# Hybrid decoder block on eight cores: one modulation piece less ahead of each period's weight tiles

## The diff under test

In each period SyncE's loop over the pieces stops one piece earlier. The piece left over is issued in the next period, behind that period's weight tiles. A loop behind the last period would issue pieces still left, if there were any. The number of loads, their sizes, their slots and all waits inside `w_load` and `ada_load` are as before.

```
--- before.py
+++ after.py
@@ -556,10 +556,12 @@
                 while t < NM and t - WS < done:
                     w_load(t)
                     t += 1
-                while q < 4 * KT and q - AW < sum(ADA_PIECES[:n + 1]):
+                while q < 4 * KT and q - AW < sum(ADA_PIECES[:n + 1]) - 1:
                     ada_load(q)
                     q += 1
-
+            while q < 4 * KT:
+                ada_load(q)
+                q += 1
 
             w_load(NM)
             w_load(NM + 1)
```

## The computation

```
mod = cond @ w_ada[l] + b_ada[l]
sh_m, sc_m, gt_m, sh_f, sc_f, gt_f = jnp.split(mod[:, None, :], N_MOD, axis=-1)
hn = modulate(rms_norm(h, norm_mix_gain[l]), sh_m, sc_m)
proj = hn @ w_in[l]
```

## The kernel as it stood

| | |
|---|---|
| Runs | median of 3: 597.61 us (595.21 to 602.8) |
| Profiled execution | 595.09 us; span of its slowest core 593.5 us |
| Spans of cores 0 to 7 | 593.5, 583.4, 589.4, 593.0, 581.9, 584.3, 588.7, 587.8 us |
| Mean granted clock, cores 0 to 7 | 0.952, 0.973, 0.967, 0.967, 0.975, 0.967, 0.964, 0.955 |
| TensorE matmul, core 0 | 526.4 us busy (89% of the span) |
| VectorE, ScalarE, GpSimd, core 0 | 381.8, 217.7, 197.2 us busy |
| Loads of `w_in` tiles | 26 of 512 KB, median 5.3 us from issue to landing |
| Loads of `w_ada` pieces | 32 of 512 KB, median 5.0 us |

### Profiler output for the unedited kernel

The page is one execution under the profiler, slowest core; times in us unless marked ns, Lnnn a source line. Parts: engine busy times, 40 slices in busy tenths (PEclk is TensorE's granted clock), DMA queues, the critical chain, the costliest instruction groups (busy, mean ns, idle before and its releaser), DMA issues.

```text
span 593.5 us, 15073 instructions; the slowest of 8 cores (581.9 to 593.5 us)
## 1 busy us (share of the span) xinstructions
PE 526.4 (89%) x6095; PEld 411.3 (69%) x6095; DVE 381.8 (64%) x624; ACT 217.7 (37%) x311; POOL 197.2 (33%) x133
## 2 busy tenths in 40 slices
PE   0989999999898998988987899999879879999993
PEld 0558778888686887866765667767667637888882
DVE  2578438578966889692547546547424438988944
ACT  3354332323240332513250142151116218866822
POOL 8845614302441677651353052050002820000000
PEclk9999978999898999879988989999979999999998
DMA  8988324544555663013200000000075869999420
GB/s 223 305 288 264 117 72 137 147 142 146 155 196 167 205 208 130 2 56 103 76 2 1 5 4 2 5 3 2 4 285 181 308 211 269 348 340 385 158 107 36
DMA packets 18376, 85.98 MB, mean 145 GB/s; under 512 B 2116, under 2 KB 2820, under 8 KB 13060
## 3 DMA queue, kind: packets, MB, share of 16 engines
q1 hardware_dynamic: 17312, 83.43, 42.7%
q10 hardware_dynamic: 772, 1.51, 0.9%
q0 software_dynamic: 224, 0.08, 0.3%
HBM read 84.49 MB, written 0.52 MB: 143 GB/s over the span
## 4 chain that ended last, share of the span: by engine, by line
PE 64%; DMA 10%; DVE 8%; issue 7%; ACT 6%; POOL 3%; SPq 1%; DVEq 0%; ACTq 0%; POOLq 0%
PE ps L1690 11%; PE ps L1882 8%; PE ps L1804 7%; PE ps L1594 7%; PE ps L2085 6%; DMA w_raw<-w_in 5%; DMA ada_mw<-w_adam 5%; PE ps L2115 4%; PE ps L2090 3%; PE ps L1744 3%; PE ps L1656 2%; PE ps L2045 2%; PE ps L1852 2%; POOL w_lo L682 1%; ACT Um L964 1%
## 5 line engine op out<-in xcount | busy, mean ns | idle before, releaser
L682 POOL TENSOR_TENSOR w_lo<-w_raw,w_hi 128x1024 fp32r<-128x1024 f32 x26 | 67.8, 2618 | 119.3 <-ACT w_hi L821 119.3
L1594 PE MATMUL ps<-ones,tri 128*128 128x512 bf16 x212 | 62.7, 420 | 7.7 <-ACT Um L964 2.8
L821 ACT ACTIVATE w_hi<-w_raw 128x1024 fp32r<-128x1024 f32 x26 | 27.5, 1058 | 97.3 <-DMA w_raw<-w_in 97.3
L1690 PE MATMUL ps<-hn_hi,w_lo 128*128 128x512 f32 x160 | 54.8, 425 | 0.4 <-POOL w_lo L682 0.4
L952 ACT ACTIVATE Xq<-ps 128x192 f32<-128x192 f32 x40 | 13.2, 331 | 111.9 <-PE ps L1882 111.9
L1206 DVE SCALAR_TENSOR_TENSOR ada_acc<-ada_w,cols,ada_acc 128x1024 f32<-128x1024 f32 x28 | 49.2, 1756 | 5.2 <-DMA ada_w<-w_ada 2.4
L1690 PE MATMUL ps<-hn_lo,w_hi 128*128 128x512 f32 x160 | 51.6, 405 | 0.0
L1690 PE MATMUL ps<-hn_hi,w_hi 128*128 128x512 f32 x160 | 51.1, 401 | 0.0
L1137 DVE SCALAR_TENSOR_TENSOR acc<-ps,cols,acc 128x1023 f32<-128x1023 f32 (+2 forms) x36 | 46.1, 1279 | 3.6
L1535 DVE TENSOR_TENSOR g_lo<-g_raw,g_hi 128x2048 fp32r<-128x2048 f32 x20 | 44.9, 2286 | 3.9 <-ACT g_hi L926 3.9
L1594 PEld LDWEIGHTS ps<-ones,tri 128*128 128x128 bf16 x212 | 19.4, 107 | 27.5 <-issue 17.9
(11 more groups left out here) (275 smaller groups left out, 1183.5 us busy)
## 6 DMA issues: line engine op xcount, KB each, us to landing
g_raw<-w_gu SPq DMA_DIRECT2D x22, 1024.0 KB, 10.3
ada_w<-w_ada SPq DMA_DIRECT2D x32, 512.0 KB, 5.0
w_raw<-w_in SPq DMA_DIRECT2D x26, 512.0 KB, 5.3
d_raw<-w_down SPq DMA_DIRECT2D x11, 1024.0 KB, 8.6
ada_mw<-w_adam SPq DMA_DIRECT2D x8, 1024.0 KB, 13.8
hn_f<-x_t SPq DMA_DIRECT2D x8, 512.0 KB, 11.1
wo<-w_out SPq DMA_DIRECT2D x1, 4096.0 KB, 14.8
gate_m<-b_ada ACTq DMA_DIRECT2D x1, 512.0 KB, 5.4
```

The source lines that it names most:

```text
L682: g.tensor_tensor(w_lo[slot(t)][:, :, :], w_raw[slot(t)][:, :, :], w_hi[slot(t)][:, :, :].bitcast(F32), ALU.subtract).then_inc(s_wlo, 1)
L821: a.activation(w_hi[slot(t)][:, :, :], w_raw[slot(t)][:, :, :], ACT.Copy).then_inc(s_whi, 1)
L1594: t_.matmul(ps[:, b, :], tri[:, :].bitcast(BF16)[:, 0:P], ones[:, :].bitcast(BF16).unsqueeze(1).to_broadcast([P, 2, 2 * P]), start=True, s ...
L1690: last = t_.matmul(ps[:, bank + b, :], w[slot(t)][:, k, :], h[:, k, b * HALF:(b + 1) * HALF], start=(k == 0 and i == 0), stop=(k == KT - 1 ...
```

## Forecast, written ahead of the run

TensorE, 89% busy, bounds the kernel through core 0; its waits and low clock around z0 and kv6 give 3.2 to 4.5 us, about 4, all else zero: from median 597.61 to 593.6 us, 8-in-10 range 587.5 to 600.5.

## Timing with the edit

Faster: a run takes 1.0% less time than it did.

The changed kernel takes 590.96 us (median of 20 runs) against 597.97 us for the kernel before, measured again beside it. The ratio is 0.9898, with a 95% interval of 0.9875 to 0.9922: 6.1 us less, clear of noise and well inside 2%. The forecast was 593.6 us and a gain of 4 us. Ratios and mean spans here leave out executions in which a die's clock was disturbed.

What follows compares the result with a forecast made beforehand.

Steps and rivals of the forecast that it cites:

- The waits before z0 and kv6, and the clock behind them: Projection stage, core 0: TensorE's waits of 2.43 and 0.36 us and the low clock shrink, gaining 3.2 to 4.5 us.
- Tiles 8 and 9, "1.39 us earlier": SyncE's loads of period 3: tile 8 issued at 121.86 instead of 123.25 us, one vector piece plus its gap.
- Tile 10, "2.78 us": Tiles 10 and 11 gain 1.39 us inherited from tiles 8 and 9 plus 1.39 us of their own.
- The inheritance: Earlier tiles 8 and 9 free ScalarE's logarithm and VectorE's pieces: 1.39 us for tile 10, bounds nothing to 3.38.
- of its own: Tiles 10 and 11 issued 1.39 us earlier because the piece directly ahead of them is held back.
- Landing of tile 10, "1.5 us": With one piece fewer ahead, tile 10 lands 1.5 us faster, from 6.77 us to the median; bounds nothing to 3.6.
- The other tiles at zero: Tiles 12 to 21 bring no gain, as core 0 has no wait for tiles 12 to 20.
- Piece 22 1.4 us late, covered: Piece 22, behind tile 17, lands 1.4 us late for VectorE; 1.52 us idle before kv8's convolution covers it: zero cost.
- No wait for the modulation sum: TensorE shows no wait at the sums of the modulation row of period 9.
- the slower rival: Held-back piece 22 comes too late, TensorE waits up to 2.5 us for the modulation sum: 601 us, chance 0.11.
- The norm scalars' 2.25 us unchanged: TensorE's 2.25 us wait at 188.72 us on core 0, for VectorE's norm scalars rather than a tile, stays.
- the rival with the larger gain: Core 0's low clock after the 188.7 us wait goes too, 3.4 us, and core 3 is relieved: 589 us, chance 0.12.

Runs made afterwards that it cites:

- the experiment on piece 8: Against the kernel before, only piece 8 held back, so tiles 6 and 7 alone pass a piece; ratio 0.9928 (0.987 to 0.9986).
- Profiles with the new late order: Changed kernel, kernel holding pieces back only from period 4 on, changed kernel with extra loads; z1 to NA takes 84.6, 83.8, 83.3 us.
- the kernel with the unused matmuls: Kernel before plus ten unused matmuls on TensorE in the wait before z0; ratio 1.0103 (1.004 to 1.017), two cores at low clock in two of three runs.

## Looking back

### Why the prediction was right, and where it missed

- **The waits before z0 and kv6, and the clock behind them:** right in place and mechanism. They vanish on all eight cores, with the clock at 1.00. The size was too small: part A gained 4.9 us in the mean.
- **Tiles 8 and 9, "1.39 us earlier":** mis-sized. Measured 4.1 us on core 0 and 3.0 in the mean. I had left tiles 6 and 7 out of the chain, since SyncE waited for TensorE ahead of them. Their issue hardly moved but the landing of tile 7 did, by 1.7 us in the mean, and ScalarE's exponential, VectorE's pieces and SyncE's next release follow from it. This is the step that failed, and the experiment on piece 8 shows it: tile 8 goes out 2.4 us earlier in the mean with nothing changed in front of it.
- **Tile 10, "2.78 us":** 6.2 us on core 0, 5.4 in the mean. The inheritance, taken as 1.39 with a bound of 3.38, ran to its bound and beyond on core 0: VectorE's wait for the logarithm went altogether. The part "of its own" gave about 1 us when done alone.
- **Landing of tile 10, "1.5 us":** 1.6 us on core 0 (6.9 to 5.3), 1.2 in the mean (7.4 to 6.2). The term was right and was applied at one tile out of several.
- **The other tiles at zero:** missed. It was true for core 0's rows alone, and other cores did wait in part B. Profiles with the new late order have a part B 2.1 us shorter.
- **Piece 22 1.4 us late, covered:** 1.73 us late (two pieces in that row). TensorE did not wait there.
- **No wait for the modulation sum:** held at the sum that piece 22 feeds (in kv9), where no core waits; missed at the next one. Core 0 waits 2.73 us for it in kv11 and VectorE 1.31 us for piece 31. On that core the slower rival's mechanism exists, at another piece, for 0.7 us more than the wait that stood there; in the mean of the cores the wait at this sum is 0.3 us shorter than before.
- **The norm scalars' 2.25 us unchanged:** missed. It is 0.95 us on core 0, as on the other cores before (0.8 to 1.6 us), and the clock of 0.57 behind it is 1.00 there now. This is the mechanism of the rival with the larger gain, on core 0 alone; as the kernel before, profiled again, has 1.01 us at this place on core 0, the long wait may have been chance.
- **Core 0 stays the slowest:** missed; core 1 does in that execution. The term for core 0 stood for all cores, and the gain came out at 6.1 instead of 4.0 us.
- **The Trainium skill's rule (DMA: Bandwidth & Descriptors, Queues, rings and completion order)** gave, as an estimate, 1.7 us for one transfer taken from ahead of tile 10 (6.77 / 4: the three pieces of the earlier trace rows and the tile itself, not four transfers ahead of it). The traces agree in size: 1.6 us on core 0 and 1.2 in the mean for tile 10, 2.8 and 1.7 for the landing of tile 7. I used it for one tile where three pairs of tiles stand in one chain.

The place and the mechanism of the main term were right; that the time came so near the forecast is in part luck, as the terms put at zero for part B and for the other cores were not zero. Nor does the stated range say much: 587.5 to 600.5 us also holds the kernel before, at 597.97.

What stays open: what the low clock is worth by itself (the accounting above gives it 1.5 of part A's 4.9 us, no experiment separates it), and how much a plain 4 KB-row transfer in front costs. TensorE's wait at the last modulation sum, 1.5 us in the mean of the cores, is what a next version would have to move; none was run.

### What to carry to other kernels

When a load is moved behind others, the transfers that it used to precede can land earlier, also those whose issue waited for something else: price the landing of each, not only its release. Follow the first landing that moves around the whole loop (here load, ScalarE, VectorE, the next load), as it comes back each period. And where the slowest of eight cores is decided by chance, read the mean over the cores before pricing a stage at zero from the rows of one.

### What the runs showed of the hardware

A single 512 KB load (rows of 512 bytes) issued without any wait ahead of two tiles, three times in the stage, undid a gain of 4.9 us in the mean of the cores, though the loads of the whole kernel average only 145 GB/s.

TensorE's waits of nearly the same length were followed by the low clock on one core and not on another. In the kernel before, 2.43 us on core 0 was followed by 3.4 us at 0.50, and 1.84 and 1.56 us on core 2 by none. In the kernel with the unused matmuls, at about 121 us, 2.02 us on core 0 was followed by 3.4 us at 0.50, and 1.95 us on core 3 by none.
